# Long pieces of the planned order split, and transposed blocks moved to the two SSD banks

## What was changed

The scheduler's long pieces become single instructions: ScalarE's two table exponentials (`de`), exponential and logarithm (`pel`), its V copy and tanh (`tokA`, `tokZ`), the four decay exponentials of a chunk (`dec`); VectorE's gates (`tokG`, `tokD`), scan pieces, `oam`, reciprocal and attention outputs (`rinv`, `att1`, `att`), `t1a` and `t1`; TensorE's two parts of a chunk's output (`ya`, `y`). Durations in the plan are given anew for them, and units are made to end in their order. TensorE's transposed blocks go to `YB` and `CBK` in turn, and leave the rotation of the projection banks; they wait for the last chunk of the step before to leave that bank, and the first chunk of their step waits for ScalarE's copies. In the order of units, C of step 0 comes before the second table transposition. The mathematics stays the same.

```diff
     first = [("fdt", 0), ("k", 0), ("xs0", 0), ("q", 0), ("xs1", 0), ("tab", 0), ("k", 1), ("xs0", 1), ("q", 1),
-             ("fdt", 1), ("xs1", 1), ("B", 0), ("B", 1), ("tab", 1), ("C", 0), ("C", 1)]
+             ("fdt", 1), ("xs1", 1), ("B", 0), ("B", 1), ("C", 0), ("tab", 1), ("C", 1)]
     first += [("tok%d" % tt, q) for q in (0, 1) for tt in range(4)]
...
-    out, later = [], []
-    for kind, s in first + rest:
-        out.append((kind, s))
-        if kind == "tab":
-            continue
-        later = [(n - 1, tok) for n, tok in later]
-        out += [tok for n, tok in later if n == 0]
-        later = [(n, tok) for n, tok in later if n > 0]
-        if kind in ("xs0", "xs1", "B") and on_pe(s):
-            later.append((3, ("tr", kind, s)))
-    return out + [tok for n, tok in later]
+    return first + rest
...
-        if u[0] == "tr":
-            XORD[u[1:]] = len(XORD)
-        elif u[0] != "tab":
+        if u[0] in ("xs0", "xs1", "B") and on_pe(u[1]):
+            XORD[u] = len(XORD)
...
+def tr_bank(x):
+
+    return YB if x % 2 == 0 else CBK
+
+
+def tr_ahead(n, bank):
+
+    s = n // 4
+    if n % 4 or s == 1 or not on_pe(s):
+        return []
+    steps = (0, 1) if s == 0 else (s,)
+    return [u for u in XORD if u[1] in steps and tr_bank(XORD[u]) == bank]
+
...
+            add("act", p, act(128), ("de1", s), [("tab2", s)])
+            add("act", p, act(128), ("de", s), [("de1", s)])
...
+                before += [("unit",) + w + (3,) for w in UCOUNT if UCOUNT[w] == UCOUNT[u] - 1]
...
+            if kind != "C" and on_pe(s):
+                x = XORD[u]
+                before = [("fin", kind, s)] + [("trc",) + w for w in XORD if XORD[w] == x - 2]
+                before += [("tr",) + w for w in XORD if XORD[w] == x - 1]
+                if s >= 2:
+                    before += [("t1", 4 * s - 1)] if tr_bank(x) == YB else [("cbc", 4 * s - 1), ("car", 4 * s - 1)]
+                add("pe", r + 10, 0.25, ("tr", kind, s), before)
+                prior = [("st", 4 * s - 5 - (s % 4 == 1))] if kind == "B" else [
+                    ("y", 4 * s - 5), ("xd", 4 * s - 5), ("st", 4 * s - 5 - (s % 4 == 1))]
+                add("act", r + 10, act(512), ("trc", kind, s), [("tr", kind, s)] + (prior if s >= 2 else []) + [
+                    ("trc",) + w for w in XORD if XORD[w] == x - 1])
...
-            add("act", r - 40, act(128) + act(384), ("tokA", kind, s), [made] + before + att_end(s - 2))
-            add("dve", r - 40, dve(128) + dve(256), ("tokD", kind, s), [("tokA", kind, s)] + (
-                [("att", s - 2, 1), ("uu", 4 * s - 5)] if s >= 2 else []))
+            add("act", r - 40, act(128), ("tokA", kind, s), [made] + att_end(s - 2))
+            add("act", r - 40, act(384), ("tokZ", kind, s), [("tokA", kind, s)] + before)
+            add("dve", r - 40, dve(128), ("tokG", kind, s), [("tokZ", kind, s)] + ([("att", s - 2, 1)] if s >= 2 else []))
...
+                add("dve", rk, dve(258), ("oam1", s), [("pv", s, kb), ("oaf", s - 1, 1), ("att", s - 1, 1)] + tables(q))
+                add("dve", rk, dve(258), ("oam", s), [("oam1", s)])
...
+                add("dve", rk, dve(2), ("rinv", s, j // 2), [("oaf", s, j // 2)] + ([("att", s - 2, j // 2)] if s >= 2 else []))
+                add("dve", rk, dve(128, 1) + 0.12, ("att1", s, j // 2),
+                    [("rinv", s, j // 2), ("tokD", "tok3", s)] + ([("st_att", s - 2)] if s >= 2 else []))
+                add("dve", rk, dve(128, 1) + 0.12, ("att", s, j // 2), [("att1", s, j // 2)])
...
+            for h in range(4):
+                add("act", t - 2, act(128, 1), ("dec", n, h), [("dec", n, h - 1)] if h else
+                    [("sel", n)] + tables(q) + ([("y", n - 2)] if n >= 2 else []))
...
-            add("pe", t, 4 * mm(64) + (mm(256) if c else 0.0), ("y", n), [("mt", n)] + tok_ready(("xs0", "xs1"), s) + (
-                [("t1", n - 1)] if n else []) + ([("prv", n - 1)] if c else []))
+            add("dve", t, dve(512), ("mt", n), [("dec", n, 3), ("cbc", n)])
+            first = [("mt", n)] + [("trc",) + u for u in tr_ahead(n, YB)] + tok_ready(("xs0", "xs1"), s) + ([("t1", n - 1)] if n else [])
+            if c:
+                add("pe", t, 4 * mm(64), ("ya", n), first)
+                add("pe", t, mm(256), ("y", n), [("ya", n), ("prv", n - 1)])
+            else:
...
+                for u in tr_ahead(n, CBK):
+                    g.wait_ge("trc", XORD[u] + 1)
...
+                for u in tr_ahead(n, YB):
+                    g.wait_ge("trc", XORD[u] + 1)
...
             elif what == "tr":
                 kind, s = piece[1:]
-                v = take_bank(PLACE[("tr", kind, s)]).bitcast(BF16)
+                x = XORD[(kind, s)]
+                v = banks[tr_bank(x)].bitcast(BF16)
                 src = conv_out(kind, s)
                 g.wait_ge("fin", VORD[(kind, s)] + 1)
+
+                g.wait_ge("trc", x - 1)
+                if s >= 2 and tr_bank(x) == YB:
+                    g.wait_ge("t1", 4 * s)
+                elif s >= 2:
+                    g.wait_ge("cbc", 4 * s)
+                    g.wait_ge("car", states(4 * s - 1))
                 g.wait_ge("setup", 4)
                 for c in range(4):
```

More of the change, by code:

```diff
@@ L161, in count_units @@
         place += 2 if u[0] == "tab" else 1
-        if u[0] == "tr":
-            XORD[u[1:]] = len(XORD)
-        elif u[0] != "tab":
+        if u[0] in ("xs0", "xs1", "B") and on_pe(u[1]):
+            XORD[u] = len(XORD)
+        if u[0] != "tab":
             units += 1
@@ L246, in free_bank @@
         return (("res", 4 * place_of[1] + place_of[2] + 1),)
-    if kind == "tr":
-        return (("trc", XORD[place_of[1:]] + 1),)
     s = place_of[1]
@@ L372, in bank_readers @@
         return [[("tab1", s)], [("cd", s), ("tab2", s)]]
-    if kind == "tr":
-        return [[("trc", u[1], s)]]
     if kind == "fdt":
@@ L382, in bank_readers @@
         return [[("res", u[1], u[2])]]
-    return [[("tokA", kind, s), ("tokD", kind, s)]]
+    return [[("tokZ", kind, s), ("tokD", kind, s)]]
 READERS = {}
@@ L448, in plan @@
         freed = READERS.get(place - 3, [])
[L449 to L454, removed]
         r = rank_of[u]
@@ L461, in plan @@
             add("act", p, act(128), ("cd", s), [("tabE", s)])
-            add("dve", p, 0.8, ("tab2", s), [("cd", s)])
-            add("act", p, 2 * act(128), ("de", s), [("tab2", s)])
+            add("dve", p, 0.75, ("tab2", s), [("cd", s)])
+            add("act", p, act(128), ("de1", s), [("tab2", s)])
+            add("act", p, act(128), ("de", s), [("de1", s)])
             add("dve", p, 0.6, ("tab3", s), [("de", s)])
             add("act", p, act(128) + 1.3, ("ln", s), [("tab3", s)])
-            add("dve", p, 0.7, ("tab4", s), [("ln", s)])
+            add("dve", p, 0.9 if s else 0.3, ("tab4", s), [("ln", s)])
             if s:
-                add("act", p, 1.5, ("et", s), [("tab4", s)])
+                add("act", p, act(32), ("et", s), [("tab4", s)])
             continue
@@ L480, in plan @@
                 before.append(block_piece(10 * i + KORD.index(kind)))
+            if j == 3:
+                before += [("unit",) + w + (3,) for w in UCOUNT if UCOUNT[w] == UCOUNT[u] - 1]
             add("pe", 1e6 + r + 0.2 * j, 4 * mm(512), ("unit", kind, s, j), before)
@@ L485, in plan @@
             add("act", p, act(512, 2), ("px", s), [made] + ([("tabT", s - 1)] if s else []))
-            add("dve", p, dve(512), ("pab", s), [("px", s)])
-            add("act", p, 2 * act(512) + 2.6, ("pel", s), [("pab", s)])
-            add("dve", p, 3.1, ("pscan", s), [("pel", s)] + ([("row", s - 1)] if s else []))
+            add("dve", p, dve(512), ("pab", s), [("px", s)] + ([("tab4", s - 1)] if s else []))
+            add("act", p, act(512), ("pel1", s), [("pab", s)])
+            add("act", p, act(512) + 1.28, ("pel", s), [("pel1", s)])
+            add("dve", p, dve(512), ("psp", s), [("pel", s)])
+            add("dve", p, dve(512, 0, 2) + 0.15, ("plg", s), [("psp", s)])
+            if s:
+                add("dve", p, 0.14, ("pcy", s), [("plg", s)])
+            add("dve", p, 1.25, ("pscan", s), [("plg", s)] + ([("row", s - 1), ("pcy", s)] if s else []))
             add("sp", p, 1.0, ("row", s), [("pscan", s)], (81920, 30.0, 0.0))
@@ L515, in plan @@
             before = [back] if back in g.pieces else []
-            add("act", r - 40, act(128) + act(384), ("tokA", kind, s), [made] + before + att_end(s - 2))
-            add("dve", r - 40, dve(128) + dve(256), ("tokD", kind, s), [("tokA", kind, s)] + (
-                [("att", s - 2, 1), ("uu", 4 * s - 5)] if s >= 2 else []))
+            add("act", r - 40, act(128), ("tokA", kind, s), [made] + att_end(s - 2))
+            add("act", r - 40, act(384), ("tokZ", kind, s), [("tokA", kind, s)] + before)
+            add("dve", r - 40, dve(128), ("tokG", kind, s), [("tokZ", kind, s)] + ([("att", s - 2, 1)] if s >= 2 else []))
```

(142 more changed lines are left out.)

## The computation

```python
proj = x @ w_in                      # q, k, v, f_logit, z_att, z_ssd, xbc, dt_raw
log_f = log_sigmoid(f_logit + b_forget)
att = fox_attention(q, k, v, log_f) * silu(z_att)     # causal softmax with bias F[t] - F[s]
xbc = silu(causal_depthwise_conv(xbc, conv_w, conv_b))
xs, Bm, Cm = split(xbc)
y = ssd_chunked(xs, softplus(dt_raw + dt_bias), -exp(a_log), Bm, Cm) + d_skip * xs
y = gated_group_rmsnorm(y, z_ssd, ssd_norm_w)
x = layer_norm(alpha * x + concat(att, y) @ w_out, ln_g, ln_b)
```

## Baseline

| what | value |
|---|---|
| time, median of 3 | 1689.28 us |
| profiled execution, its own time | 1690.75 us |
| span of its slowest core (of 1681.3 to 1688.9) | 1688.9 us |
| TensorE matmuls busy | 1641.2 us, 97% |
| VectorE, ScalarE, GpSimd busy | 68%, 49%, 54% |
| chain that ended last: TensorE, DMA | 92%, 4% |
| mean granted TensorE clock, eight cores | 0.994 to 0.997 |

### One profiled run, no edit

One profiled execution on the slowest core, in us unless ns is written; L12 is line 12 of the kernel. 1 busy time (PEld: TensorE's weight loads), 2 busy tenths in 40 slices (PEclk: granted clock), 3 DMA queues, 4 the chain that ended last, 5 costly groups with the idle time before them and its releaser, 6 DMA issues.

```text
span 1688.9 us, 34472 instructions; the slowest of 8 cores (1681.3 to 1688.9 us)
## 1 busy us (share of the span) xinstructions
PE 1641.2 (97%) x9108; PEld 802.6 (48%) x9108; DVE 1147.4 (68%) x2342; ACT 831.6 (49%) x1979; POOL 904.0 (54%) x1377
## 2 busy tenths in 40 slices
PE   5989999999999999999999999999999999999997
PEld 2444445454455445545454455455554544444443
DVE  2567767776877787777768777877787756444444
ACT  2656665565666666666666666666566610000000
POOL 2155656563766667666756775666677523222221
PEclk9999999999999999999999999999999999999999
DMA  9945673785549245733872373238566686444421
GB/s 173 149 66 94 98 120 67 130 112 99 112 89 149 60 98 109 131 79 79 124 110 71 84 126 70 65 79 135 104 122 126 186 211 190 137 137 137 138 94 75
DMA packets 193705, 191.48 MB, mean 113 GB/s; under 512 B 118828, under 2 KB 137132, under 8 KB 189292
## 3 DMA queue, kind: packets, MB, share of 16 engines
q1 hardware_dynamic: 164348, 126.89, 32.2%
q0 software_dynamic: 29168, 62.40, 24.1%
HBM read 198.74 MB, written 39.85 MB: 141 GB/s over the span
## 4 chain that ended last, share of the span: by engine, by line
PE 92%; DMA 4%; DVE 1%; issue 1%; POOL 1%; ACT 0%; DVEq 0%; POOLq 0%; ACTq 0%; SPq 0%
PE bank L935 38%; PE bank L922 25%; PE bank L1044 20%; PE bank L999 4%; PE bank L975 3%; DMA xq<-xT 2%; DMA rowb<-arowd 2%; PE bank L1022 1%; PE bank L1034 1%; PE bank L1026 1%; PE bank L1011 0%; POOL xq L1491 0%; DVE acc L1297 0%; PE bank L946 0%; DVE xt L1483 0%
## 5 line engine op out<-in xcount | busy, mean ns | idle before, releaser
L935 PE MATMUL bank<-xq,slab 128*128 128x512 bf16 x3072 | 727.2, 381 | 3.5 <-ACT acc L1122 2.8
L922 PE MATMUL bank<-slab,xq 128*128 128x512 bf16 x2048 | 485.4, 380 | 4.4 <-ACT acc L1122 2.6
L935 PEld LDWEIGHTS bank<-xq,slab 128*128 128x128 bf16 x3072 | 294.4, 98 | 313.1 <-issue 11.4
L1297 DVE SCALAR_TENSOR_TENSOR acc<-u,cst,acc 128x512 f32<-128x512 f32 x384 | 329.2, 865 | 36.5 <-ACT acc L1122 25.7
L922 PEld LDWEIGHTS bank<-slab,xq 128*128 128x128 bf16 x2048 | 197.0, 98 | 212.4 <-issue 7.7
L1178 ACT ACTIVATE dec<-rowb,nb 128x128 bf16<-128x128 f32 x512 | 162.8, 392 | 21.6 <-PE bank L1026 18.8
L1164 ACT ACTIVATE P<-bank,boff 128x512 bf16<-128x512 f32 x192 | 131.4, 684 | 66.9 <-PE bank L975 65.4
L1044 PE MATMUL bank<-wo,mTa 128*128 128x512 bf16 x704 | 163.7, 379 | 0.0
L1584 POOL TENSOR_TENSOR t<-t,xd 128x256 f32<-128x256 f32 x128 | 108.6, 848 | 68.9 <-DVE t L1423 64.4
L1446 DVE SCALAR_TENSOR_TENSOR xt<-xt,bank 128x512 f32<-128x512 f32 x64 | 43.9, 685 | 140.6 <-PE bank L1044 140.6
L1196 ACT ACT_TABLE_LOAD x1 | 1.3, 1283 | 273.3 <-DVE xt L1466 273.3
(11 more groups left out here) (123 smaller groups left out, 2258.8 us busy)
## 6 DMA issues: line engine op xcount, KB each, us to landing
slab<-whalf POOLq DMA_DIRECT2D x70, 512.0 KB, 7.5
rowb<-arowd SPq DMA_DIRECT2D x128, 256.0 KB, 3.6
xt<-x_tok SPq DMA_DIRECT2D x16, 1024.0 KB, 4.9
out<-xt SPq DMA_DIRECT2D x15, 1024.0 KB, 4.0
gbc<-growd SPq DMA_DIRECT2D x32, 256.0 KB, 4.3
mixd<-yn SPq DMA_DIRECT2D x128, 64.0 KB, 2.5
xq<-xT POOLq DMA_DIRECT2D x15, 512.0 KB, 33.0
wo<-w_out POOLq DMA_DIRECT2D x11, 512.0 KB, 10.7
```

Of the source, the lines that this page charges most:

```text
L922: ins = e.matmul(bk[:, :], xq[q][:, 4 * j + k, tt * 128:(tt + 1) * 128], sv[:, k, :], start=j == 0 and k == 0, stop=j == 3 and k == 3)
L935: ins = e.matmul(bk[0:w, :], sv[:, 4 * j + k, :], xq[q][:, 4 * j + k, :], start=j == 0 and k == 0, stop=j == 3 and k == 3)
L1297: e.scalar_tensor_tensor(out=a[:, :], in0=U[v % 3][:, k:k + 512], scalar=cw2[:, blk * 4 + k:blk * 4 + k + 1], in1=a[:, :], op0=ALU.mult, o ...
```

## Forecast, written ahead of the run

TensorE was taken to bound the kernel from 300 us to the output projection, with gains only earlier: most of 5.4 us of bank waits plus some of 3.6 us of clock, less costs, about 4 us; forecast 1685 us, range 1677 to 1692.

## Measured

New time over old: 0.9935, so faster.

The changed kernel takes 0.9935 of the time before (95% interval 0.9925 to 0.9945), about 11 us less. Its median over all 20 runs is 1683.3 us; some runs of either kernel are longer, with a lower granted clock on cores of one die, and without these, as in the ratio, the medians are 1680.7 us now and 1691.6 us before. The profiled execution took 1681.81 us, with a slowest core of 1680.0 us.

What follows compares the result with a forecast made beforehand.

Steps and rivals of the forecast that it cites:

- The bank waits: Between 60 and 160 us, TensorE's waits for projection banks ScalarE frees late: most of 5.4 us expected to go.
- The second half of the reason: Splitting ScalarE's and VectorE's long pieces lets the projection banks' readers come sooner; no size of its own.
- the other waits: TensorE's early waits not for projection banks, as at the very start on first loads: expected to stay.
- the 2.9 us for the carried state: TensorE's wait between 60 and 160 us, 2.9 us, said to be rooted in slow loads that stay.
- The clock: Two 20 us windows between 60 and 160 us at granted clock 0.91: some of 3.6 us expected back.
- The cost that was feared: Transposes in the state-space banks must wait for the previous chunk and hold up the next; no size given.
- from 300 us on nothing could change: TensorE busy 300.00 of 300.00 us between 600 and 900 us; splitting there cannot shorten the span.

## Looking back

### Why the prediction was right in direction and short in size

**The main cause.** The time fell because TensorE's transposed blocks no longer take a place in the rotation of the three projection banks. With that alone the kernel took 0.992 of the time before (0.9884 to 0.9956), as the full change did (0.9935); with all the splits but the blocks still in the rotation, and the old order of C and the tables, it took 1.0021. TensorE's idle time between 42 and 300 us, mean of eight cores, was 13.8 us before, 5.1 us with the blocks moved alone, 12.2 us with the splits alone and 2.3 us with the full change.

**How a transposed block of 0.4 us costs microseconds.** A unit may start when the place three before its own is free, so what counts is what stands between. These are the places around two waits of the kernel before, and the same units with the blocks out of the rotation:

```
before  36:xs1_2  37,38:tab_2  39:tok0_2  40:tr_xs0_2  41:B_2
moved   30:xs1_2  31,32:tab_2  33:tok0_2  34:B_2
before  55:tok0_3  56:tr_xs0_3  57:B_3  58:tok1_3
moved   46:tok0_3  47:B_3  48:tok1_3
```

In the second case tok1 of step 3 needs the bank of tok0, with one unit and one short transposed block between instead of the two units and more that the rotation was made for. Matmuls counted up to the gap (208 of token units, tok0 complete) identify the unit that waits, for 1.75 us, until VectorE has read the bank:

```profile
201.52 0.41 DVE L1334 SCALAR_TENSOR_TENSOR gz<-tz,bank 128x256 bf16<-128x256 f32 x1
...
202.07 1.89 PE L922 MATMUL bank<-slab,xq 128*128 128x512 bf16 x8 [1.75 <-DVE gz L1334]
```

With the blocks moved, tok1's place needs the second bank of the tables, free long before. In the first case tok0 of step 2 needs the bank of xs1, and only the tables stand between. With the blocks moved, B of step 2 needs the tables' first bank and not their second, so the plan puts B ahead of tok0 and fills the gap with its 16 matmuls. Before, it could not, and TensorE stood for 2.60 us while ScalarE ran a table load and a tanh ahead of the reader of the bank:

```profile
142.11 1.28 ACT L1128 ACT_TABLE_LOAD   x1 [0.23 <-DVE acc L1297]
...
143.41 0.63 ACT L1128 ACTIVATE u<-acc 128x512 f32<-128x512 f32 x1
...
143.94 0.76 ACT L1122 ACTIVATE acc<-bank,cst 128x512 f32<-128x512 f32 x1
...
144.85 1.24 PE L922 MATMUL bank<-slab,xq 128*128 128x512 bf16 x4 [2.60 <-ACT acc L1122]
```

The plan gives that tanh 0.62 us and no load. The Trainium skill (ScalarE: Activation LUTs, What ACT_TABLE_LOAD costs) gives about 1283 ns for the load, and about 1380 ns more for a drain. The load here took 1.28 us, as stated; the tanh began 0.02 us behind it, and the 0.23 us of idle time ahead of it ended with VectorE, so a drain of that length does not show.

**The bank waits: right, and a little larger than forecast.** The prediction expected most of 5.4 us of waits for projection banks, read on core 0, to go, both because the transposed blocks leave the rotation and because split pieces let the banks' readers come sooner. On the mean of eight cores the waits for ScalarE's and VectorE's readers of those banks were 7.0 us (5.2 for ScalarE, 1.8 for the token units' gates); 1.1 us were left with the blocks moved alone and none after the full change. The second half of the reason held as well, but did not pay: with the splits alone 2.6 us of these waits were left, and 2.9 us for transposed blocks not yet made and 3.8 us for the C-B product stood in their place.

**The mis-sized term: the other waits.** The prediction left all other waits in place, the 2.9 us for the carried state above all, because slow loads seemed to be their root, and it ended at 4 us in all. The full change took 11.5 us of early idle time out of the mean core; only about 0.3 us for the carried state, late blocks and the like were left beside 1.5 us for the first weight loads. The waits for scores, probabilities and gates, 3.4 us before, were gone with the blocks moved alone too; a likely reason, not shown, is that the order is planned anew around a TensorE that is not stopped. The SSD wait near 100 us was no matter of the loads alone: with the blocks moved alone waits for the C-B product and the carried state took 3.6 us on the mean core (2.5 us before), with the splits and the old order of tables and C the carried state took 0.9 us, and in the full change 0.1 us (0.5 us in the kernel with one copy moved, whose planned order is the same up to 300 us). So beside the moved blocks the splits do remove waits, above all 2.9 us for the C-B product, and the new order of C another 1.1 us for a bank; but no gain in time can be told from them, 0.992 without and 0.9935 with, intervals overlapping.

**The clock: won back early, lost elsewhere.** Some of 3.6 us was expected back. In the stretch that was meant it came: the windows of core 0 that ran at a mean granted clock of 0.91 of 2.4 GHz ran at 1.00, and between 42 and 300 us the eight cores had a granted clock of 0.98 or 0.99 before and of 0.99 or 1.00 after. One minus the granted share, times the length, is 3.4 us there before and 0.6 us after, on the mean core. But the clock was 1.00 on all cores between 300 and 600 us before and 0.98 to 1.00 after, behind the new waits there, which is 1.9 us by the same measure, and the first 42 us lost 0.9 us more. Over the whole span the mean of the eight cores is 0.9955 before and 0.9953 after. So what the clock gave early was lost again, and why TensorE's busy time for the same matmuls still fell by 4.1 us stays open.

**The cost that was feared did not come.** Transposed blocks in the SSD banks were to wait for the chunk before. In the changed kernel TensorE's 60 transposes (line 980, slowest core) waited 0.2 us for another engine, and that for their input:

```profile
its engine sat idle before it (us, times) until:
  issue: 0.5, 1
  DVE xsf L1376: 0.2, 1
```

**A cost came from where none was looked for.** The prediction held that from 300 us on nothing could change, TensorE being busy without a gap. But idle time between 300 and 600 us grew from 1.2 to 4.4 us on the mean core, 11.4 us on the slowest. The wait is for one DMA transpose, of an x block of step 7, that landed as late as 28.5 us after its issue, behind two copies on the same queue and among weight loads on another. Such a late landing was there before, too: the same transpose took 15.4 to 27.4 us (mean of eight cores 21.7 us), with at most 1.7 us of waiting, against 19.2 to 28.5 us (mean 23.0 us) in the changed kernel. It now lands 15.5 us earlier (at 379.9 instead of 395.4 us), but TensorE, not counting the wait itself, comes to the block 23 us earlier (at 376.4 instead of 399.2 us). With the copies issued behind the transposes, the stretch fell to 1.3 us of idle time and the slowest core from 1680.0 to 1672.8 us. In the changed kernel the two queues shared the DMA engines of core 1 nearly evenly, 46.5% and 47.0% of their time between 335 and 395 us. The Trainium skill (DMA: Bandwidth & Descriptors, Issuing engines are not separate DMA queues) says that transfers of all issuing engines run on the same 16 engines and interleave; those shares agree.

So two errors partly cancelled: early waits of 11.5 us went where the forecast counted about 4 us in all, clock included, and 3.1 us that were counted as safe were lost again. The direction was earned; that the size, 11 us less instead of 4, stayed inside the range owes something to the width of the range and to the second error. What stays open is how far the waits other than those for the banks fell by the rotation itself and how far by the new plan that any change of a piece brings. That it is no luck of one plan is borne out by four kernels with the blocks in the SSD banks, in three different early orders, that idled 2.3 to 5.1 us in the early stretch, against 12.2 and 13.8 us of the two with the blocks in the rotation.

### What to carry to other kernels

In a rotation of a few buffers every place counts the same, however short its work: a short block in between takes a whole unit's length from the time in which the buffer before it must be read, so short blocks belong in another bank that is idle at the time. Splitting work into finer pieces for a scheduler can shorten some waits and lengthen others; here it paid nothing measurable, so such a split is worth a run by itself. And a stage that is busy without a gap can hide transfers that land just in time: after a change that speeds up what comes before, look there for new waits for loads.

### What was not expected of the hardware

A DMA transpose that lands 2.4 us after its issue at the shortest (core 6, 340 to 392 us) took 28.5 us among other transfers on core 1, and its issue held SyncE's queue 12.06 us instead of 1.2 us at the shortest (that of the transpose ahead of the copies 3.86 us). After the 11.4 us wait on core 1 the granted clock of TensorE was 0.79 in the window 370 to 390 us, where it was 1.00 before and after. The wait cost more than its length: the first four projection matmuls behind it took 1.71 us, where three took 0.66 us ahead of it.

```profile
300.00:370.00 70.00, 70.00 (x418) 35.52 (x417) 46.43 (x107) 44.64 (x108) 41.98 (x67) 1.00 0.94 121
370.00:390.00 20.00, 8.55 (x46) 3.88 (x44) 2.95 (x4) 3.75 (x6) 2.03 (x5) 0.79 1.10 108
390.00:600.00 210.00, 210.00 (x1214) 105.13 (x1213) 160.24 (x353) 130.34 (x317) 134.22 (x220) 1.00 0.48 98
```
